# A hybrid encoder layer on eight cores: a new rule for the order of issue, and squares of x on GpSimd

**Profile.** The page is one execution under the profiler, slowest core; times in us unless marked ns, Lnnn a source line. Parts: engine busy times, 40 slices in busy tenths (PEclk is TensorE's granted clock), DMA queues, the critical chain, the costliest instruction groups (busy, mean ns, idle before and its releaser), DMA issues.

```text
span 1978.4 us, 24149 instructions; the slowest of 8 cores (1944.1 to 1978.4 us)
## 1 busy us (share of the span) xinstructions
PE 1771.2 (90%) x8208; PEld 723.0 (37%) x8208; DVE 962.8 (49%) x1209; ACT 1089.0 (55%) x1362; POOL 264.6 (13%) x295
## 2 busy tenths in 40 slices
PE   4888857767589989998999999999999999999997
PEld 2433322222133333333434333343344444444443
DVE  2355747645254654545725465444426545544241
ACT  3657968787675795577656777766612112121010
POOL 2223524423000111011100121200000000000000
PEclk8988978888899999999999999999999999999999
DMA  9548787687625436544546335545377686665622
GB/s 179 177 147 180 144 174 152 147 146 165 193 80 145 131 94 194 172 133 116 150 148 195 110 110 175 164 127 155 112 224 226 177 272 186 192 196 160 186 75 79
DMA packets 145044, 311.00 MB, mean 157 GB/s; under 512 B 19168, under 2 KB 27616, under 8 KB 144256
## 3 DMA queue, kind: packets, MB, share of 16 engines
q1 hardware_dynamic: 129488, 247.96, 43.9%
q0 software_dynamic: 15440, 61.49, 13.7%
HBM read 282.51 MB, written 69.99 MB: 178 GB/s over the span
## 4 chain that ended last, share of the span: by engine, by line
PE 69%; ACT 10%; issue 8%; DMA 7%; DVE 5%; SPq 1%; POOL 0%; ACTq 0%; POOLq 0%; DVEq 0%
PE ps_all L1044 28%; PE ps_all L1054 13%; PE ps_all L971 7%; PE ps_all L1036 5%; PE ps_all L999 5%; PE ps_all L1014 4%; PE ps_all L1015 3%; ACT arena L1113 3%; DMA lr_d<-arena 2%; DMA arena<-rs_d 2%; ACT arena L1124 2%; ACT arena L1066 1%; DMA arena<-rope 1%; PE ps_all L966 1%; DMA rs_d<-arena 1%
## 5 line engine op out<-in xcount | busy, mean ns | idle before, releaser
L1044 PE MATMUL ps_all<-arena 128*128 128x512 bf16 x2816 | 638.0, 381 | 17.4 <-DVE arena L1325 9.5
L1113 ACT ACTIVATE arena<-ps_all 128x1024 bf16<-128x1024 f32 x512 | 501.9, 1024 | 214.8 <-PE ps_all L999 152.6
L1044 PEld LDWEIGHTS ps_all<-arena 128*128 128x128 bf16 x2816 | 270.3, 98 | 363.6 <-issue 50.2
L1163 ACT ACTIVATE arena<-ps_all 128x512 f32<-128x512 f32 x176 | 105.4, 599 | 399.8 <-PE ps_all L1044 398.7
L1054 PE MATMUL ps_all<-arena 128*128 128x512 bf16 x1408 | 315.4, 380 | 0.0
L1325 DVE SCALAR_TENSOR_TENSOR arena<-arena,ps_all 128x512 f32<-128x512 f32 x176 | 120.6, 685 | 252.2 <-ACT arena L1163 252.1
L971 PE MATMUL ps_all<-arena 128*128 128x512 bf16 x832 | 209.1, 402 | 17.4 <-DVE arena L1192 8.0
L1014 PE MATMUL ps_all<-arena 128*65 128x512 bf16 x512 | 203.6, 398 | 16.1 <-ACT arena L1113 13.2
L1015 PE MATMUL ps_all<-arena 128*65 128x512 bf16 x512 | 199.6, 390 | 0.0
L1054 PEld LDWEIGHTS ps_all<-arena 128*128 128x128 bf16 x1408 | 137.0, 98 | 168.7 <-issue 6.7
L999 PE MATMUL ps_all<-arena 64*128 64x512 bf16 x1024 | 164.6, 390 | 34.8 <-ACT arena L1113 34.0
(11 more groups left out here) (76 smaller groups left out, 1510.1 us busy)
## 6 DMA issues: line engine op xcount, KB each, us to landing
arena<-wd_s SPq DMA_DIRECT2D x128, 352.0 KB, 3.5
arena<-wg_s SPq DMA_DIRECT2D x176, 256.0 KB, 2.7
arena<-wu_s SPq DMA_DIRECT2D x176, 256.0 KB, 2.7
arena<-xT SPq DMA_DIRECT2D x64, 512.0 KB, 8.3
arena<-wo_s SPq DMA_DIRECT2D x64, 256.0 KB, 3.5
outT<-arena POOLq DMA_DIRECT2D x64, 256.0 KB, 3.3
xl_d<-arena POOLq DMA_DIRECT2D x32, 256.0 KB, 4.6
gl_d<-arena POOLq DMA_DIRECT2D x32, 256.0 KB, 8.1
```

The lines of the kernel that those rows point to most:

```text
L1044: ins = mm(out, lhsT=wr[w_slot[n]][:, k, :], rhs=u2T[:, k, :], start=k == 0, stop=k == 7)
L1113: q.at(act(out=Pb[i % NPB], in_=bank(pair(i)[0], 1024), func=AF.Exp, scale=0.125)).then_inc(exped, 1)
L1163: q.at(act(out=tg[f % (RING_LATE[2] if late else RING_EARLY[2])], in_=bank(bank_of[("gu", g, item[2], 0)]), func=AF.Tanh, scale=0.5)).then ...
```

**Starting point.**

| | before |
|---|---|
| time, median of 3 (us) | 1978.97 (1975.39 to 2257.36) |
| profiled execution: time, span of its slowest core (us) | 1979.9, 1978.4 |
| spans of the eight cores (us) | 1944.1 to 1978.4 |
| TensorE busy in the span | 1771.2 us (90%) |
| ScalarE busy | 1089.0 us (55%) |
| VectorE busy | 962.8 us (49%) |
| GpSimd busy | 264.6 us (13%) |
| moved by DMA | 311.00 MB, mean 157 GB/s |

**Computes.**

```python
u = rms_norm(h, norm_mix)                       # (16, 2048, 1024)
q, k, v, xl, gl = split(u @ w_in)               # w_in 1024 x 1792
attn = block_attention(rope(rms_norm(q)), rope(rms_norm(k)), v)   # 8 heads, 2 kv heads, no mask
xc = centred_depthwise_conv(xl)                 # 4 taps
y = rg_lru(xc, forward) + rg_lru(xc, backward)  # gates: block-diagonal products, then a scan over time
lru = y * gelu(gl)
mixed = concat(rms_norm(attn), rms_norm(lru))
h = h + mixed @ w_out
u = rms_norm(h, norm_ffn)
h = h + (silu(u @ w_gate) * (u @ w_up)) @ w_down   # inner width 2816
```

**Modification.**

`xsq` of chunks 1 to 7 becomes a new kind, `xsp`, that GpSimd executes as a product of x with itself; chunk 0 stays on ScalarE. A cast may be issued from a modelled 60 us on, as soon as the modelled backlog of the DMA wires is below 2.351 us; before, the casts were issued at 150 us and every 9.45 us from there. The tiles of chunk 0 that need a cast weight now have that cast as a predecessor in the scheduler. `to_mixer` computes for each item the longest way to the first feed-forward tile, and the scheduler's sum takes 0.02 of it off. The larger weight rings come into use at chunk 4 instead of 5, the first loads for `dn` are issued at the 13th tile pair of chunk 0 instead of with the first mixer load, and ranks, paces and other constants of the scheduler are reset (the line of ranks is left out).

```diff
-MID, LATE = 5, 5
+MID, LATE = 4, 4
...
-    "xsq": ("ACT", 0.59), "xr": ("ACT", 1.35), ...
+    "xsq": ("ACT", 0.59), "xsp": ("POOL", 1.3), "xr": ("ACT", 1.35), ...
...
-EARLY = 54
+EARLY = 50
...
-KB_PER_US = 200.0
-RELEASE_EARLY = 2.945
-PACE = 8.622
-C1_AT = ((0, 12), (1, 6), (2, 6), (2, 18))
+KB_PER_US = 235.0
+RELEASE_EARLY = 0.472
+PACE = 3.3
+C1_AT = ((0, 4), (0, 20), (1, 20), (2, 2))
...
-            add("xsq", g, k)
+            add("xsp" if g else "xsq", g, k)
...
-        return [("mnm", g, 1, 3), ("res", g)]
+        return [("mnm", g, 1, 3), ("res", g)] + ([("wcast", "wo", 3)] if g == 0 else [])
...
-        return [("u2", g, 7), ("dn", g - 1, 7, 1)]
+        cast = [("wcast", "wu" if item[3] else "wg", min(item[2] // 2 | 1, 10))] if g == 0 else []
+        return [("u2", g, 7), ("dn", g - 1, 7, 1)] + cast
...
-        return [("gu", g, NFC - 1, 1), ("ff", g, 11 * item[3] + 10)]
+        return [("gu", g, NFC - 1, 1), ("ff", g, 11 * item[3] + 10)] + ([("wcast", "wd", item[2] | 1)] if g == 0 else [])
...
-PACE_FROM = 122
+PACE_FROM = 123
 MIX_RING, DOWN_RING = 6, 4
+
+def to_mixer(of, known):
+    goal = ("gu", 0, 0, 0)
+    prior = {x: [p for p in after(x) if p in known] for x in known}
+    for items in of.values():
+        for x, y in zip(items, items[1:]):
+            prior[y].append(x)
...
+    tail = dict.fromkeys(known, 0.0)
+    for x in reversed(done):
+        t = tail[x] + (3.5 if x[0] in KB else KINDS[x[0]][1] + LAG)
+        for p in prior[x]:
+            tail[p] = max(tail[p], t)
+    return tail
...
-                t = max(t, ends[p])
+                t = max(t, ends[p] + (WEIGHT_LEAD if p[0] == "wcast" else 0.0))
...
-            t = max(t, CAST_AT + CAST_STEP * at[kind])
+            t = max(t, CAST_AT + CAST_STEP * at[kind], wire - CAST_ROOM)
...
-            due = t + WORTH * rank - AGE * (t - ready[kind])
+            due = t + WORTH * rank - AGE * (t - ready[kind]) - TAIL * tail[items[at[kind]]]
...
-CAST_AT = 150.0
-CAST_STEP = 9.45
-WORTH = 0.3
-XSQ_AT = 4
-
-SPARE = {'pj': 1, 'xss': 1, 'gate': 0}
-AGE = 0.1
-FEAR = 0.803
+WEIGHT_LEAD = 2.736
+CAST_ROOM = 2.351
+CAST_AT = 60
+CAST_STEP = -0.299
+WORTH = 0.15
+XSQ_AT = 6
+
+SPARE = {'pj': 0, 'xss': 1, 'gate': 0}
+AGE = 0.025
+TAIL = 0.02
+FEAR = 0.568
...
+        if item == ("gu", 0, 12, 0):
             d_loads([n for n in after_d[None] if d_slot[n] < RING_EARLY[1]])
...
-                elif kind == "xsq" and g == 0:
+                elif kind == "xsp":
+                    k = item[2]
+                    q.wait_ge(x_ss, 8 * g + k - 3)
+                    q.wait_ge(x_in[k // 2], 16 * (g + 1))
+                    q.at(engine.tensor_tensor(out=xsq[k % 4], in0=xin[:, k, :], in1=xin[:, k, :], op=ALU.mult)).then_inc(x_sq, 1)
+                elif kind == "xsq":
```

More of the change, by code:

```diff
@@ L98 @@
     "gu": ("PE", 1.75), "dn": ("PE", 2.4),
-    "xsq": ("ACT", 0.59), "xr": ("ACT", 1.35), "ev": ("ACT", 0.6), "qr": ("ACT", 1.35), "exp": ("ACT", 1.02),
+    "xsq": ("ACT", 0.59), "xsp": ("POOL", 1.3), "xr": ("ACT", 1.35), "ev": ("ACT", 0.6), "qr": ("ACT", 1.35), "exp": ("ACT", 1.02),
     "tanh": ("ACT", 0.63), "decay": ("ACT", 1.1), "root": ("ACT", 1.1), "mr": ("ACT", 1.35), "hr": ("ACT", 1.35),
@@ L111 @@
 }
-RANK = {'xss': 0, 'pj': 6.5, 'qy': 0, 'qz': 0, 'score': 1, 'pv': 3, 'gate': 2, 'mss': 0, 'hss': 0, 'out': 4, 'gu': 6, 'dn': 5, 'xsq': 3, 'xr': 1, 'ev': 1, 'qr': 0, 'exp': 2, 'tanh': 2, 'decay': 2, 'root': 2, 'mr': 2, 'hr': 0, 'hsq': 3, 'gt': 1, 'u': 1.5, 'ev1': 4, 'qm': 0, 'rot': 0, 'o': 0, 'sums': 0, 'tap': 3, 'gx': 3, 'rx': 3, 'scan': 1, 'lro': 5, 'att': 3, 'msq': 2, 'mnm': 0, 'ra': 1, 'hadd': 1, 'u2': 1, 'gs': 0, 'ff': 0, 'hd': 0, 'st': 0, 'tap0': 1, 'cast': 1, 'square': 1, 'both': 1, 'wcast': 2, 'hs': 0, 'x': 2, 'rope': 0, 'q': 0, 'os': 0, 'rs': 0, 'cl': 0, 'zg': 0, 'lrs': 0, 'rec': 0, 'res': 0, 'attl': 0}
+RANK = {'xss': 0, 'pj': 6.5, 'qy': 1, 'qz': 2, 'score': 1, 'pv': 2.5, 'gate': 2, 'mss': 0.5, 'hss': 1, 'out': 4, 'gu': 8, 'dn': 5, 'xsp': 1, 'xsq': 5, 'xr': 2.5, 'ev': 1, 'qr': 0, 'exp': 2, 'tanh': 2, 'decay': 4, 'root': 3, 'mr': 3, 'hr': 1, 'hsq': 4.5, 'gt': 1.0, 'u': 4.0, 'ev1': 5.0, 'qm': 0, 'rot': 0, 'o': 1, 'sums': 3.5, 'tap': 5, 'gx': 3.0, 'rx': 4, 'scan': 0, 'lro': 7.5, 'att': 2.5, 'msq': 2, 'mnm': 1, 'ra': 0.5, 'hadd': 1, 'u2': 2, 'gs': 0, 'ff': 0.5, 'hd': 2, 'st': 0, 'tap0': 1, 'cast': 0, 'square': 0, 'both': 4.0, 'wcast': 1.5, 'hs': 0, 'x': 1.0, 'rope': 2, 'q': 2.5, 'os': 0.5, 'rs': 0, 'cl': 2, 'zg': 0, 'lrs': 3.5, 'rec': 2, 'res': 0, 'attl': 2.0}
 KB = {"x": 512, "rope": 512, "q": 128, "os": 256, "rs": 16, "cl": 512, "zg": 512, "lrs": 256, "rec": 512, "res": 2048,
@@ L241, in after @@
         return [("rot", g - 2, 5), ("xsq", 0, 7)]
-    if kind == "xsq":
+    if kind in ("xsq", "xsp"):
         k = item[2]
@@ L245, in after @@
     if kind == "xss":
-        return [("xsq",) + item[1:]]
+        return [("xsp" if g else "xsq",) + item[1:]]
     if kind == "xr":
@@ L402, in paced @@
     return [("gu", g, min(fc, NFC - 1), 1)]
-PACE_FROM = 122
+PACE_FROM = 123
 MIX_RING, DOWN_RING = 6, 4
+def to_mixer(of, known):
[4 more added lines that the diff above has]
+            prior[y].append(x)
+    done, seen, stack = [], {goal}, [(goal, iter(prior[goal]))]
+    while stack:
+        x, rest = stack[-1]
+        p = next(rest, None)
+        if p is None:
+            stack.pop()
+            done.append(x)
+        elif p not in seen:
+            seen.add(p)
+            stack.append((p, iter(prior[p])))
+    tail = dict.fromkeys(known, 0.0)
[4 more added lines that the diff above has]
+    return tail
 def order_all():
@@ L411, in order_all @@
     known = {x for items in of.values() for x in items}
+    tail = to_mixer(of, known)
     at = {kind: 0 for kind in of}
```

**Effect.** New time over old: 1.0064, so slower.

The kernel after the change takes 1990.03 us (median), the kernel before 1978.93 us. The ratio of after to before is 1.0064, with a 95% interval of 1.0039 to 1.0089: slower by 0.6%, where 1943 us was forecast. The page and the other views are of the slowest core, core 1 after and core 4 before. Ratios leave out the executions that one die ran at a lower clock; the medians count them.

The account below looks back on a forecast made before the run. The prediction took a chain hopping between engines and transfers to set the pace of the first 550 us, with no engine full. Gains of 17, 12 and 7 us gave 1979 - 36 = 1943 us, range 1895 to 1990.

Parts of the forecast that it names:

- Casts issued from 60 us on, in gaps, leave the middle of the front end freer: 12 us.: Middle of the front end, where DMA is 0.82 and 0.89 busy and recurrence output waits 21.9 us: 12 us gained.
- 56 squares off ScalarE are worth 17 us.: First 550 us: moving 56 of 64 squares takes 34.8 us off ScalarE, half counted as on the path: 17 us.
- Giving precedence to what leads to the mixer: 7 us.: Thin stretch before the mixer, within the first 550 us: shortened by another 7 us.
- The way in which it might be slower.: Front end: exponentials' 34.0 us waits and store's 21.9 us wait double, squares gain 17: 2018 us; chance over 2% slower 0.14.
- The sum.: Whole kernel: 1979 - 36 = 1943 us, range 1895 to 1990; chance of within 2% 0.42.

**Why the prediction was wrong.**

**The main cause.** The change makes the kernel 0.6% slower because the last nine weight casts leave GpSimd's queue within 3.9 us, and a 256 KB store of the recurrence's output, issued among the last of them from SyncE, takes 60.2 us to land, where it took 5.4 us before. VectorE waits 56.5 us for it, and the engines that need VectorE wait too: TensorE's longest wait is 54.7 us. With only the eight casts of `w_down` moved behind that store, the changed kernel took 0.9863 of the time of before instead of 1.0064, and the store landed after 6.3 us. With only the burst put into the kernel before, it took 1.0265, and the store took 53.1 us to land.

**"Casts issued from 60 us on, in gaps, leave the middle of the front end freer: 12 us."** This is the step that failed. The prediction took the scheduler's spacing for the chip's. The rule spaces casts in its model: the eight of `w_down` at 437.2 to 492.7 us. On the chip nothing holds a cast but the instruction ahead of it in GpSimd's list, and after the recurrence's last product there is none, so all went out at once, at 462.5 to 465.9 us. The wait of the recurrence's output for an earlier store, which was to shrink from 21.9 us, became 72.6 us. Nor did the casts come earlier on the whole: the first went out at 97.2 us instead of 151.7, but by 300 us there were 8 instead of 15, by 460 us 25 instead of 33, and the last was issued at 465.9 us against 467.4. The kernel's text gave the condition (no wait on the cast), and the order of GpSimd's list can be worked out from the scheduler; the prediction used neither.

**"56 squares off ScalarE are worth 17 us."** The duration on GpSimd was right (1.08 us measured, 1.0 us forecast). The worth was wrong: with the squares back on ScalarE the changed kernel took 1.0072 of before against 1.0064, and without the burst 0.9848 against 0.9863. The intervals leave room for some 10 us, not for 17: half of ScalarE's 34.8 us was not on the path in this order.

**"Giving precedence to what leads to the mixer: 7 us."** This is not decided. At 460 us the changed kernel had done 87 attention steps instead of 55, and all 832 projection products instead of 808, but with eight casts fewer issued. With the burst gone the mixer began at 508 us instead of 554, and the kernel took 27 us less than before. That run had moved the casts of `w_down` out of the front end, which the change does not do; how much of the 27 us is the precedence, another constant of the order, or the later casts was not taken apart.

**The way in which it might be slower.** The prediction named two things together: scores held up by exponentials, twice 34.0 us, and casts bunched on the wire, twice the wait of 21.9 us. The first did not come: 36.0 us. The second did, and more than threefold: 72.6 us. The 2018 us forecast for this way were too slow: at 460 us the changed kernel stood 32 attention steps ahead, at 560 us 6 behind, so that the front end's lead paid for most of the stall.

**The sum.** 1943 us was forecast, with a range to 1990 us, and 1990.03 us measured. That the time stayed within 2% of before, which had a chance of 0.42, is luck: a gain and a loss that the sum did not hold nearly cancel. The burst costs 40 us (1.0064 against 0.9863 of 1979 us), and without it the kernel lies 27 us below before, against 36 us forecast.

**What to carry to other kernels.**

A time in a static schedule is a wish: in this kernel an instruction without a wait of its own started when the one ahead of it on its engine was done, eight casts in 3.9 us where the model had 55 us. So look for runs of DMA issues with nothing between them, and tie bulk transfers to a semaphore of the work that they are to run beside. A bulk transfer that nobody awaits can still stall the chip through a small one that somebody does, even from another queue; look at the time from issue to landing of the small one. When a change is a new order, one trace of the kernel with its longest hole named tells more than its constants.

**What the runs showed of the hardware that was not expected.**

The casts and the store were issued on different queues, GpSimd's (q0) and SyncE's (q1), and yet the store took 60.2 us to land in the kernel after, against 5.4 us before. How the two shared the DMA engines can be counted in the kernel after, from 496 to 522 us, when both had work throughout. This is its DMA view of that stretch (queue: packets, MB, share of the engines' time):

```profile
DMA packets 380, 3.06 MB, mean 118 GB/s; under 512 B 63, under 2 KB 253, under 8 KB 253
...
q0 software_dynamic: 190, 2.86, 96.3%
q1 hardware_dynamic: 190, 0.19, 2.5%
```

190 packets against 190: the counts are those of queues that take turns, one packet each. But a packet of the casts holds 15 KB (2.86 MB / 190) and one of SyncE's 1 KB (0.19 MB / 190), so equal turns gave the casts 96.3% of the engines' time and SyncE's queue 6% of the bytes. The DMA engines were full the whole while, at 118 GB/s. In the kernel before with the burst put in, from 486 to 530 us, the counts are 324 and 310. In the Trainium skill, the page "DMA: Bandwidth & Descriptors", section "Queues, rings and completion order", says that each DMA engine goes round the queues that have work and switches only after a whole packet; this trace agrees, with the 190 and 190; the counts do not show the turns themselves. The same page of the Trainium skill, section "Issuing engines are not separate DMA queues", says that transfers issued by different engines run on the same 16 DMA engines and interleave; the 60.2 us of the store on SyncE's queue behind casts on GpSimd's agree with it.

The store also had work of its own queue ahead of it. SyncE had issued a 512 KB load of the gate 0.4 us earlier, and that load landed after 29.2 us; with the casts of `w_down` moved, the same load took 6.0 us and the store 6.3 us. The other cores show the same: on all eight the store took 56.5 to 60.2 us.
